# Latent attention rebuilt: roots as numbers per token, keys projected with tokens on partitions

**Profile.** One profiled execution on the slowest core, in us unless ns is written; L12 is line 12 of the kernel. 1 busy time (PEld: TensorE's weight loads), 2 busy tenths in 40 slices (PEclk: granted clock), 3 DMA queues, 4 the chain that ended last, 5 costly groups with the idle time before them and its releaser, 6 DMA issues.

```text
span 2998.3 us, 43215 instructions
## 1 busy us (share of the span) xinstructions
PE 2809.1 (94%) x17144; PEld 2479.9 (83%) x17144; DVE 1916.2 (64%) x2619; ACT 1168.2 (39%) x1477; POOL 118.0 (4%) x227
## 2 busy tenths in 40 slices
PE   3889999999999888899999999999999999878999
PEld 3779997899999888888888778888888888654999
DVE  5877679567768766687575356546666466534555
ACT  3445454544444655532224224213242132413543
POOL 0010000000000000000000000000000000000000
PEclk9999999999999999999999999999999999868999
DMA  7677766446667877455452333444434443200455
GB/s 275 218 243 256 263 211 222 145 169 199 232 209 230 300 253 241 165 195 186 138 190 84 105 100 109 156 142 152 167 106 150 144 156 126 71 8 0 165 185 168
DMA packets 116613, 512.10 MB, mean 171 GB/s; under 512 B 12608, under 2 KB 16064, under 8 KB 116304
## 3 DMA queue, kind: packets, MB, share of 16 engines
q1 hardware_dynamic: 81776, 382.12, 37.8%
q0 software_dynamic: 32112, 117.45, 11.8%
q10 hardware_dynamic: 2544, 9.96, 0.9%
HBM read 508.43 MB, written 1.05 MB: 170 GB/s over the span
## 4 chain that ended last, share of the span: by engine, by line
PE 74%; DVE 14%; ACT 5%; issue 4%; DMA 3%; ACTq 0%; DVEq 0%; SPq 0%; POOLq 0%
PE PS L1833 20%; PE PS L1835 20%; PE PS L1834 20%; DVE wlo L967 5%; DMA raw<-in_wstream 2%; ACT whi L525 2%; PE PS L1945 2%; PE PS L1949 2%; PE PS L1946 2%; DVE ada L988 1%; PE PS L1844 1%; DVE ada_first L988 1%; PE PS L2516 1%; DMA ada<-in_adastream 1%; PE PS L2515 1%
## 5 line engine op out<-in xcount | busy, mean ns | idle before, releaser
L525 ACT ACTIVATE whi<-raw 128x1408 fp32r<-128x1408 f32 (+2 forms) x540 | 720.1, 1344 | 872.8 <-PE PS L1835 754.5
L967 DVE TENSOR_TENSOR wlo<-raw,whi 128x1408 fp32r<-128x1408 f32 (+2 forms) x540 | 842.3, 1580 | 253.0 <-ACT whi L525 252.1
L1833 PE MATMUL PS<-h_hi,whi 128*128 128x256 f32 (+1 forms) x2656 | 863.1, 325 | 16.0 <-DVE wlo L967 7.4
L1835 PE MATMUL PS<-h_hi,wlo 128*128 128x256 f32 (+1 forms) x2656 | 858.7, 323 | 0.0
L1834 PE MATMUL PS<-h_lo,whi 128*128 128x256 f32 (+1 forms) x2656 | 855.3, 322 | 0.0
L1833 PEld LDWEIGHTS PS<-h_hi,whi 128*128 128x128 f32 x2656 | 500.1, 188 | 60.2 <-DVE wlo L967 10.0
L1835 PEld LDWEIGHTS PS<-h_hi,wlo 128*128 128x128 f32 x2656 | 500.4, 188 | 43.1
L1834 PEld LDWEIGHTS PS<-h_lo,whi 128*128 128x128 f32 x2656 | 499.2, 188 | 43.7 <-issue 0.2
L1833 PE MATMUL PS<-hid_hi,whi 128*128 128x256 f32 (+1 forms) x1232 | 405.0, 329 | 4.3 <-DVE wlo L967 4.3
L1835 PE MATMUL PS<-hid_hi,wlo 128*128 128x256 f32 (+1 forms) x1232 | 403.8, 328 | 0.0
L1834 PE MATMUL PS<-hid_lo,whi 128*128 128x256 f32 (+1 forms) x1232 | 402.1, 326 | 0.0
(11 more groups left out here) (432 smaller groups left out, 3271.3 us busy)
## 6 DMA issues: line engine op xcount, KB each, us to landing
raw<-in_wstream SPq DMA_DIRECT2D x244, 704.0 KB, 4.7
raw<-in_wstream SPq DMA_DIRECT2D x176, 768.0 KB, 5.0
ada<-in_adastream POOLq DMA_DIRECT2D x222, 512.0 KB, 4.5
raw<-in_wstream SPq DMA_DIRECT2D x120, 512.0 KB, 3.9
ada_first<-in_adastream ACTq DMA_DIRECT2D x6, 1536.0 KB, 22.7
X<-in_xT SPq DMA_DIRECT2D x1, 1024.0 KB, 14.1
X<-in_ctxT SPq DMA_DIRECT2D x1, 1024.0 KB, 5.8
cond<-in_c_rows POOLq DMA_DIRECT2D x1, 1024.0 KB, 5.6
```

Of the source, the lines that this page charges most:

```text
L525: nc.scalar.activation(whi[:, q % SLOTS, 0:n], raw[:, q % SLOTS, 0:n], ACT.Copy).then_inc(hi_split, 1)
L967: nc.vector.tensor_tensor(wlo[:, q % SLOTS, 0:n], raw[:, q % SLOTS, 0:n], whi[:, q % SLOTS, 0:n].bitcast(F32), ALU.subtract).then_inc(lo_s ...
L1833: mm(o, left[0], right[0], start=start, stop=False)
L1835: return mm(o, left[1], right[0], start=False, stop=stop)
```

**Old kernel.**

| what | value |
|---|---|
| median of three executions | 2995.88 us (2987.46 to 2998.45) |
| span of the profiled execution | 2998.3 us |
| busy: PE, DVE, ACT | 94%, 64%, 39% |
| chain that ended last, by engine | PE 74%, DVE 14%, ACT 5%, issue 4%, DMA 3% |
| MLA, from the end of the down-projection to the first score | 2591.7 to 2707.3 us |
| MLA, the eight heads | 2707.3 to 2770.4 us |
| one copy of 128x1024 out of PSUM on DVE (L1629) | 1.22 us |
| one transpose of 128x128 in the heads (L2535, 64 of them) | 0.15 us (9.6 us in all) |
| a 128x1024 step of the rotation on DVE (L1709 to L1711) | 1.2 us |
| PEclk from 2610 to 2620 us, and from 2710 to 2720 us | 1.00, 0.50 |

**Reference program.**

```python
def mla_queries(cq, g_qa, w_uq, g_q):
    q = (rms_norm_2(cq, g_qa) @ w_uq).reshape(b, n, MLA_HEADS, QK_HEAD)     # 256 -> 8 x 192
    return rms_norm_2(q, g_q).transpose(0, 2, 1, 3)

def mla_keys_values(ckv, k_rope, g_kva, w_ukv, g_k):
    kv = (rms_norm_2(ckv, g_kva) @ w_ukv).reshape(b, n, MLA_HEADS, QK_NOPE + V_HEAD)  # 128 -> 8 x 256
    k_nope, v = jnp.split(kv, [QK_NOPE], axis=-1)
    k_r = jnp.broadcast_to(k_rope[:, :, None, :], (b, n, MLA_HEADS, QK_ROPE))
    k = rms_norm_2(jnp.concatenate([k_nope, k_r], axis=-1), g_k)
    return k.transpose(0, 2, 1, 3), v.transpose(0, 2, 1, 3)

cq, ckv, kr = mla_down(h, w_a)            # 1024 -> 256 + 128 + 64, tokens x and context
k_x, q_x = rope_tail(k_x, cos, sin), rope_tail(q_x, cos, sin)   # not for the context
p = jax.nn.softmax(q @ k.T * QK_SCALE)    # all 512 keys
ox = (p @ v) @ w_o
```

**Modification.** The two latents are multiplied by their gains straight out of PSUM and split at once, without their roots; the roots come later as numbers per token. The order of the weight panels is turned round, the two key and value panels now come before the three query panels. Keys are projected like the values, with tokens on partitions: the latent is the weight and the panel moves. Their squares are summed on ScalarE through `accum_out` (32 of 128x128), a key tile is multiplied by a factor per token and head, and TensorE then turns it back by transposes (48 of 128x128), with the gain applied in the copy out of PSUM. The rotary key is rotated once, before it is repeated over the heads. The query's root is not multiplied into the query: it is the scale of the softmax's exponent. The diagonals, the products with `ones` and the multiplications of rounds 0 to 2 are gone. Half of the turned keys (pairs 2 and 3) come after the first head's scores in TensorE's list. The core of what is new:

```diff
+        with ExitStack() as s:
+            kraw = sb("kraw", [PART, 4, MLA_HEADS * PART], F32, s)
...
@@ ScalarE @@
+                act.wait_ge(panel_used, USED0 + p0 + 4)
+                nc.scalar.activation(ckv_hi[:, :], PS[:, 2, :], ACT.Identity, scale=V("kva_g", 0)).then_inc(S("mla_scaled"), 1)
+                for f in range(2):
+                    nc.scalar.activation(cq_hi[:, f, :], PS[:, f, 0:SEQ], ACT.Identity, scale=V("qa_g", f))
+                nc.scalar.activation(late[:, 0:512].rearrange("p (f t) -> p f t", f=2), PS[:, 0:2, 0:SEQ],
+                                     ACT.Square).then_inc(S("mla_scaled"), 1)
+                act.wait_ge(S("mla_steps"), MLA_STEPS["kr_steps", 1])
+                nc.scalar.activation(late[:, 512:1536].rearrange("p (f t) -> p f t", f=2), PS[:, 2:4, :], ACT.Square).then_inc(S("mla_scaled"), 1)
+                split_hi(p0 + 7)
+                def k_squared(t):
+                    act.wait_ge(evacuated, g0 + t + 1)
+                    if t >= 2:
+                        act.wait_ge(S("mla_scaled"), MLA_SCALED["k_squared", t - 1])
+                    for h in range(MLA_HEADS):
+                        w = slice(PART * h, PART * h + PART)
+                        at = 2048 + 1024 * (t % 2) + PART * h
+                        ins = nc.scalar.activation(late[:, at:at + PART], kraw[:, t, w], ACT.Square,
+                                                   accum_out=k_squares[:, MLA_HEADS * t + h:MLA_HEADS * t + h + 1])
+                    ins.then_inc(S("mla_scaled"), 1)
...
+                k_squared(0)
+                act.wait_ge(S("mla_steps"), MLA_STEPS["lat_mean", 1])
+                nc.scalar.activation(lat_root, lat_mean, ACT.Sqrt).then_inc(S("mla_scaled"), 1)
+                k_squared(1)
+                split_hi(p0 + 8)
+                act.wait_ge(S("mla_steps"), MLA_STEPS["lat_inv", 1])
+                value_tile(0)
+                k_squared(2)
+                value_tile(1)
+                k_squared(3)
+                value_tile(2)
+                value_tile(3)
+                split_hi(p0 + 9)
+                act.wait_ge(S("mla_steps"), MLA_STEPS["k_mean", 1])
+                nc.scalar.activation(k_root, k_mean, ACT.Sqrt).then_inc(S("mla_scaled"), 1)
...
+                for j in range(3):
+                    q_squared(j)
+                    if j < 2:
+                        split_hi(p0 + 10 + j)
+                act.wait_ge(S("mla_steps"), MLA_STEPS["q_mean", 1])
+                nc.scalar.activation(q_root, q_mean, ACT.Sqrt, bias=C("eps")).then_inc(S("mla_scaled"), 1)
+                for h in range(MLA_HEADS):
+                    act.wait_ge(S("mla_turned"), MLA_TURNED["k_turned", h + 1])
+                    nc.scalar.activation(kn[:, h, :], PS[:, turn_bank(h + h // 2), :], ACT.Copy, scale=V("k_g", 0)).then_inc(S("mla_scaled"), 1)
...
@@ VectorE @@
+                dve.wait_ge(S("mla_scaled"), MLA_SCALED["lat_hi", 1])
+                nc.vector.scalar_tensor_tensor(out=ckv_lo[:, :], in0=PS[:, 2, :], scalar=V("kva_g", 0), in1=ckv_hi[:, :].bitcast(F32),
+                                               op0=ALU.mult, op1=ALU.subtract).then_inc(S("mla_steps"), 1)
+                kr = stage_b[:, 0, :]
+                nc.vector.tensor_scalar(kr, PS[:, 3, :], V("k_g", 1), None, ALU.mult).then_inc(S("mla_steps"), 1)
+                dve.wait_ge(S("mla_scaled"), MLA_SCALED["lat_hi", 2])
+                for f in range(2):
+                    ins = nc.vector.scalar_tensor_tensor(out=cq_lo[:, f, :], in0=PS[:, f, 0:SEQ], scalar=V("qa_g", f),
+                                                         in1=cq_hi[:, f, :].bitcast(F32), op0=ALU.mult, op1=ALU.subtract)
+                ins.then_inc(S("mla_steps"), 1)
+                split_lo(p0 + 7)
...
+                    nc.vector.tensor_copy(kraw[:, t, :], PS[:, bank:bank + 2, :].rearrange("p b n -> p (b n)")).then_inc(evacuated, 1)
...
+                key_tile(0)
+                dve.wait_ge(S("mla_turned"), MLA_TURNED["kr_turned", 1])
+                t1, t2 = stage_a[:, 0, 0:SEQ], stage_a[:, 0, SEQ:BOTH]
+                nc.vector.tensor_tensor(t1, kr[:, 0:SEQ], C("ax_cos"), ALU.mult)
+                link(nc.vector.tensor_tensor(t2, C("ax_sin"), PS[:, 6, 0:SEQ], ALU.mult))
+                nc.vector.tensor_tensor(kr[:, 0:SEQ], t1, t2, ALU.add).then_inc(S("mla_steps"), 1)
+                key_tile(1)
+                dve.wait_ge(S("mla_turned"), MLA_TURNED["lat_sums", 1])
+                nc.vector.tensor_scalar(lat_mean[:, 0:2], PS[:, 7, 0:2], 1.0 / Q_LORA, EPS, ALU.mult, ALU.add)
+                nc.vector.tensor_scalar(kr_mean, PS[:, 7, 6:10], 1.0 / QK_HEAD, EPS, ALU.mult, ALU.add)
+                nc.vector.tensor_scalar(lat_mean[:, 2:6], PS[:, 7, 2:6], 1.0 / PART, EPS, ALU.mult, ALU.add).then_inc(S("mla_steps"), 1)
+                key_tile(2)
+                dve.wait_ge(S("mla_scaled"), MLA_SCALED["lat_root", 1])
...
+                query_tile(0, qn[:, 0:4, :], V("q_g", 0))
+                for t in range(4):
+                    x = kraw[:, t, :].rearrange("p (h d) -> p h d", h=MLA_HEADS)
+                    nc.vector.tensor_tensor(x, x, by_tile(k_scale)[:, t, :].unsqueeze(2).broadcast_to([PART, MLA_HEADS, PART]),
+                                            ALU.mult).then_inc(S("mla_steps"), 1)
+                    if t == 1:
+                        split_lo(p0 + 10)
+                        query_tile(1, qn[:, 4:8, :], V("q_g", 0))
+                query_tile(2, qr[:, :, :], V("q_g", 1))
+                split_lo(p0 + 11)
+                dve.wait_ge(S("mla_turned"), MLA_TURNED["kr_turned", 2])
+                for t in range(4):
+                    ins = nc.vector.tensor_tensor(kr_scaled[:, t, :, :], PS[:, 6, SEQ + 64 * t:SEQ + 64 * t + 64].unsqueeze(1).broadcast_to([PART, MLA_HEADS, 64]),
+                                                  by_tile(k_inv)[:, t, :].unsqueeze(2).broadcast_to([PART, MLA_HEADS, 64]), ALU.mult)
+                ins.then_inc(S("mla_steps"), 1)
+
+                dve.wait_ge(S("mla_turned"), MLA_TURNED["q_sums", 1])
+                nc.vector.tensor_tensor(q_mean.rearrange("p (h t) -> p h t", t=2), PS[:, 7, 16:32].rearrange("p (h t) -> p h t", t=2),
...
+                nc.vector.tensor_tensor(t1, qr[:, :, :], cos, ALU.mult)
+                link(nc.vector.tensor_tensor(t2, sin, PS[:, 2:4, :].rearrange("p b (h t) -> p (b h) t", h=2), ALU.mult))
+                nc.vector.tensor_tensor(qr[:, :, :], t1, t2, ALU.add).then_inc(S("mla_steps"), 1)
...
+                for i in range(4):
+                    dve.wait_ge(S("mla_turned"), MLA_TURNED["kr_turned", 3 + i])
+                    nc.vector.tensor_copy(krt[:, i, :], PS[:, turn_bank(3 * i + 2), :]).then_inc(S("mla_steps"), 1)
+                dve.wait_ge(S("mla_steps"), MLA_STEPS["q_scale", 1])
...
@@ TensorE @@
+                def tokens_out(panel, t, bank):
+                    q = (p0 + panel) % SLOTS
+                    tok = slice(PART * t, PART * t + PART)
+                    for b in range(2):
+                        w = slice(512 * b, 512 * b + 512)
+                        ins = passes(PS[:, bank + b, :], (ckv_hi[:, tok], ckv_lo[:, tok]), (whi[:, q, w], wlo[:, q, w]), True, True)
+                    return ins
+
+                pe.wait_ge(lo_split, p0 + 5)
+                pe.wait_ge(S("mla_steps"), MLA_STEPS["lat_lo", 1])
+                tokens_out(4, 0, k_bank(0)).then_inc(S("mla_turned"), 1)
+                pe.wait_ge(S("mla_steps"), MLA_STEPS["lat_lo", 2])
+                pe.wait_ge(S("mla_scaled"), MLA_SCALED["lat_sq", 1])
+                tokens_out(4, 1, k_bank(1)).then_inc(S("mla_turned"), 1)
...
+                pe.wait_ge(S("mla_steps"), MLA_STEPS["kr_steps", 1])
+                mm(PS[:, 6, 0:SEQ], C("ax_turn"), kr[:, 0:SEQ], start=True, stop=True).then_inc(S("mla_turned"), 1)
+                tokens_out(4, 2, k_bank(2)).then_inc(S("mla_turned"), 1)
+                pe.wait_ge(evacuated, g0 + 1)
+                tokens_out(4, 3, k_bank(3)).then_inc(panel_used, 1)
+                pe.wait_ge(lo_split, p0 + 6)
+                for t in range(4):
+                    if t < 3:
+                        pe.wait_ge(evacuated, g0 + 2 + t)
+                    else:
+                        pe.wait_ge(S("mla_scaled"), MLA_SCALED["v_out", 1])
+                    tokens_out(5, t, v_bank(t)).then_inc(S("mla_turned") if t < 3 else panel_used, 1)
...
+                        for i in range(4):
+                            ins = nc.tensor.transpose(PS[:, 6, SEQ + 64 * i:SEQ + 64 * i + 64], kr[0:64, PART * i:PART * i + PART], ident[0:64, 0:64])
...
+                pe.wait_ge(S("mla_scaled"), MLA_SCALED["q_squared", 3])
+                for i in range(2 * MLA_HEADS):
+                    o = PS[:, 7, 16 + i:17 + i]
+                    at = 2048 + SEQ * (i // 4) + PART * (i % 2)
+                    mm(o, late[:, PART * i:PART * i + PART], ones[:, 0:1], start=True, stop=False)
```

(230 more changed lines are left out.)

79 lines of the change are left out of this document (17 added, 62 removed).

**After the run.** New time over old: 0.9778, so faster.

The changed kernel takes 2924.93 us (median of four executions, 2922.48 to 2931.11) beside 2991.67 us before (2985.12 to 2998.45): 66.7 us less, a ratio of 0.9778 with a 95% interval of 0.9757 to 0.9798. The two profiled executions differ by more, 2998.3 to 2920.8 us; about 10 us of that lie ahead of the change, since the down-projection ends at 2591.7 us in the one and at 2581.9 us in the other, in a part that the change does not touch (in two variants of the kernel before it ended at 2579.6 and 2578.6 us). So all that follows is measured from that point.

The account below looks back on a forecast made before the run. Bound by a chain of short TensorE, VectorE and ScalarE steps, no engine the limit: 66 to 81 us in place of 115.6, less 2 to 6 in the heads, net gain about 42; 2954 us, 8 in 10 between 2938 and 2972.

Parts of the forecast that it names:

- the three rounds: Before the first score: spreading and multiplying plus both rotations, 56 us after the last value copy, replaced by a shorter tail.
- the stage: From the first copy of the latents to the first score: 66 to 81 us in place of 115.6.
- ahead of the first projection: Start of the projections: one ScalarE and one VectorE step left, about 2 us in place of 14.6.
- key, value and query panels, small sums, waits, last squares: Projections: key/value passes about 20 us, query passes 17 to 23, small sums, rotary key's turn and waits 6, last squares 1.
- query sums: After the query squares, before the query's rotation: 9 to 18 us; the same 64 instructions took 18 before.
- rotation of the query: After the query sums, ahead of the first score: 6 us.
- first 24 transposes and copies: Last term ahead of the first score: transposes and their copies take 5 us.
- the heads, change: In the heads: the other 24 transposes, 4 us, and a later first softmax cost 2 to 6 us.
- partly given back: In the heads: part of the 2 to 6 us cost returns if scores begin at a better clock.
- The strongest way to the other side: Many waits keep the clock at 0.50 through projections and heads: about 3040 us; chance of slower 0.03.
- the prediction's own example: Rows of the profile before, cited for many waits keeping the clock at 0.50.

Follow-up runs that it names:

- run 72: Not a follow-up run: words from "had run 72 query passes", TensorE's passes over the query panels in the changed kernel, which took 8.7 us.

**Why the direction was right and the size too small.**

The prediction had a gain of about 42 us, and 66.7 were measured. The main cause of the measured gain is that links of a serial chain are gone, above all the three rounds in which roots were spread onto diagonals, repeated by products with ones and multiplied in. In the chain of the kernel before they run from 2652.11 to 2694.35 us, 42.2 us in all. The first of them, and the start of the second (start, length, engine, tile, line):

```profile
2652.11 2.30 DVE late L972
...
2654.55 6.64 PE PS L2480 x8
...
2661.29 2.35 DVE X L1677
2663.64 1.19 DVE qr L1680
...
2664.84 1.29 DVE qr L1680
...
2666.16 2.30 DVE late L972
```

Put back into the changed kernel, one such round cost 11.4 us (2924.93 to 2936.28); left out of the kernel before, the other two gave 29.3 us (2991.33 to 2962.08), with the stage ahead of the scores shorter by the same 29.3 us. With the latents' roots put back ahead of the projections the changed kernel took 12.5 us more (2937.38).

Link by link, from the chains of the two kernels, the stage ahead of the scores lost 61.4 us: 42.2 for the three rounds, 12.9 ahead of the first projection (14.6 to 1.7), 5.5 in the rotations (12.9 to 7.4, since that of the keys per head pair now happens once and off the chain), and 5.0 in the projections, sums and waits between (45.8 to 40.8), less 4.3 for the new transposes. The heads gave another 6.2. What the turned order of the panels and ScalarE's squares each did to the 5.0 us was not tried apart.

Point by point, the prediction set up the stage from the first copy of the latents to the first score as a sum of terms:

| term | forecast, us | measured after, us |
|---|---|---|
| ahead of the first projection | 2 | 1.7 |
| key, value and query panels, small sums, waits, last squares | 44 to 50 | 28.8 |
| query sums | 9 to 18 | 12.0 |
| rotation of the query | 6 | 7.4 |
| first 24 transposes and copies | 5 | 4.3 |
| the stage | 66 to 81 | 54.2 |
| the heads, change | +2 to +6 | -6.2 |

What bounds the stage was right: a chain of short steps on three engines, of which the roots and the three rounds could go. The start, the rotation and the transposes came out near their estimates, and the sums within their range. (The 18 us that the prediction read for these sums in the kernel before are the busy time of two overlapping groups; in its chain they took 13.8.)

The step that failed is the price of the projections, and with it the second row of the table: "48 passes of 0.39 to 0.43 us, about 20 us, and the query panels, 72 passes at 0.23 to 0.32 us, 17 to 23 us". The 0.39 and the 0.32 in it are means of groups, 391 and 316 ns in the profile before. A mean runs from an instruction's start to its modelled end, and the next pass starts long before that. The kernel before already showed the spacing, in its order of time (start, length, engine, line), at PEclk 1.00:

```profile
2610.01 0.28 PE L1834 MATMUL PS<-cq_lo,whi 128*128 128x256 f32 x1
2610.13 0.28 PE L1835 MATMUL PS<-cq_hi,wlo 128*128 128x256 f32 x1
2610.25 0.28 PE L1833 MATMUL PS<-cq_hi,whi 128*128 128x256 f32 x1
```

Each lasts 0.28 us by the record and they follow each other every 0.12 us. After the change the 72 query passes took 8.7 us, not 17 to 23, and the 48 key and value passes, 0.23 us apart at full clock, took 17.9 us with all small sums and waits between them, not 26. That row alone was 15 to 21 us too high, most of the 25 us by which the gain was underestimated. The Trainium skill gives a related warning in "Perfetto Trace Analysis", in the note at its head: matmul busy time is a bad metric for how close a kernel is to the roofline, because matmuls are pipelined. The trace shows that overlap here, with 0.28 us recorded for 0.12 us of time. The Trainium skill's "TensorE: Matmul & The Clock Gate", under "Wait — 56ns, not 53.3ns?", gives the spacing of back-to-back matmuls at the full clock as the moving columns over 2.4 GHz and about 2.5 ns more. For 256 and 512 columns that is an estimate of 0.11 and 0.22 us, close to the 0.12 and 0.23 of these passes.

In the same row, the sum names no price for ScalarE's squares of the keys. They run beside the passes, but they set the pace with them: from 2592.7 to 2612.3 us, where the query sums begin, the chain of the changed kernel runs over ScalarE for 16.5 of 19.6 us. So it is not shown that still cheaper passes would shorten this stretch further.

The second step that failed is the heads, for which the prediction charged 2 to 6 us for the other 24 transposes and a later softmax. The transposes are there, 2.8 us in one piece after the first scores. But the scores of the first two heads, which took 16.1 us at PEclk 0.50 before (2707.3 to 2723.4), took 8.0 us at 1.00. That this is the clock and not the new order was shown by filling TensorE's waits in the kernel before with small products: with the same head instructions the heads fell from 63.1 to 54.5 us. The prediction named this as something "partly given back"; it outweighed the cost.

The strongest way to the other side was a clock that stays at 0.50 through projections and heads, for about 3040 us. It did not come: PEclk was 0.81 in the stage and 1.00 in the heads. Nor were waits what the prediction's own example showed: in the kernel before, from 2630 to 2640 us, PEclk was 0.50 with TensorE busy for all 10 us. And the clock is not the main source of the gain. Keeping TensorE busy in the kernel before raised the stage's PEclk from 0.71 to 0.86 and brought 7 to 10 us in all (ratio 0.9977, 0.9957 to 0.9997), and 12.8 us from the end of the down-projection on in its trace. The fillers stood on the chain for 10.7 us themselves, so the clock alone may be worth up to some 24 us there (an estimate), part of it inside the rounds that the change removes. How much stays open.

**What to carry to other kernels.**

A value that is the same along a row need not be multiplied in where it is born: as a number per partition it can ride along in a copy out of PSUM, in an activation's scale or in an exponent, and each round of spreading, repeating and multiplying that this saves is 13 to 14 us of chain here at 128x2048. Price such a chain from the chain of waits, link by link, and price a run of matmuls from the spacing of their starts (or the count of them in a window at a known clock), never from the mean length of a group. When a change closes the waits ahead of a dense stretch, look at the clock that this stretch had before.

**What the runs showed of the hardware.**

In the changed kernel the granted clock fell in the middle of the query sums, with TensorE recorded as busy throughout: 64 product instructions of 128x1, each with a weight load of its own, back to back. The chain shows the step:

```profile
2614.32 0.22 PE PS L2532 x2
2614.55 0.42 PE PS L2533 x2
2614.97 0.43 PE PS L2532 x2
```

Before it the engine had run 72 query passes at PEclk 1.00 and waited 2.1 us for the last squares. From 2612.3 to 2614.5 us PEclk was 0.98, from 2614.6 to 2624.4 it was 0.50. Over the sums it was 0.59 and they took 12.0 us; at the spacing of their first pieces, 0.22 us for two, all 64 would take about 7 us (an estimate). The same sums run at 0.43 us for two all through in the kernel before, and for half of their length or more in the one with the latents' roots first and in the one with a round put back; with small 128x128 products set between them in the kernel before, they still ran at 0.43 us for the greater part. A wait as long as 2.1 us is not needed for this: in that last run TensorE waited only 0.9 us for them, PEclk was 1.00 from 2612.0 to 2615.5 us, and from 2616.2 to 2625.7 it was 0.50, with TensorE busy throughout. So a busy TensorE in the page is no sign of a full clock.
